# Order of projection tiles and of two weight loads in a hybrid decoder block

### What does this kernel compute?

```python
mod = (silu(c) @ w_ada + b_ada)                    # w_ada: 2048 x 12288
sh1, sc1, g1, sh2, sc2, g2 = jnp.split(mod, 6, axis=-1)
h = rms_norm(x, norm1_w) * (1.0 + sc1) + sh1
q, k, v, g, u = jnp.split(h @ w_in, ...)           # w_in: 2048 x 5120, 1024 columns each
ret_out = silu(g) * head_group_norm(retention(rotary(q), rotary(k), v), ret_norm_w)
ssm_g = gelu(s5_scan(u, ...))                      # 64 groups, state of 64
ssm_out = ssm_g * sigmoid(ssm_g @ w_glu + b_glu)
x = x + g1 * (concatenate([ret_out, ssm_out]) @ w_out)
h = rms_norm(x, norm2_w) * (1.0 + sc2) + sh2
gate, up = jnp.split(h @ w_gate_up, 2, axis=-1)    # 2048 x 11264
x = x + g2 * ((silu(gate) * up) @ w_down)
return rms_norm(x, final_norm_w)
```

### What was edited?

In `PROJ` the tiles A 10, A 11 and A 12 stand behind 3, 8 and 13 tiles of U's second half, where they stood behind 4, 10 and 16; A 12, which stood behind the last U tile, now has three U tiles after it. In `LOADS` the loads of A 11 and A 12 stand behind U 19 and U 24 (before: U 20 and U 26), and that of KV 2 behind U 29 (before: KV 12). At the end of the mixer GpSimd issues the load of WO 0 ahead of WO 1. The work, the slots of the ring and the order within a slot are the same.

```diff
--- before.py
+++ after.py
@@ -309,7 +309,7 @@
 
 
 PROJ = (run("U", 0, 16) + run("A", 8, 1) + run("KV", 0, 6) + run("A", 9, 1) + run("KV", 6, 6)
-        + run("U", 16, 4) + run("A", 10, 1) + run("U", 20, 6) + run("A", 11, 1) + run("U", 26, 6) + run("A", 12, 1)
+        + run("U", 16, 3) + run("A", 10, 1) + run("U", 19, 5) + run("A", 11, 1) + run("U", 24, 5) + run("A", 12, 1) + run("U", 29, 3)
         + run("KV", 12, 10) + run("A", 13, 1) + run("KV", 22, 5) + run("A", 14, 1) + run("KV", 27, 5) + run("A", 15, 1)
         + run("QK", 0, 8) + run("VG", 0, 4) + run("A", 16, 1) + run("VG", 4, 4) + run("A", 17, 1) + run("GLU", 0, 16) + run("A", 18, 1)
         + run("QK", 8, 8) + run("A", 19, 1) + run("VG", 8, 8) + run("A", 20, 1) + run("QK", 16, 8) + run("A", 21, 1)
@@ -401,8 +401,8 @@
 
 
 
-LOADS = {("A", 8): [("A", 9), ("KV", 1)], ("KV", 6): [("U", 1)], ("KV", 8): [("A", 10)], ("U", 20): [("A", 11)], ("U", 26): [("A", 12)],
-         ("KV", 12): [("KV", 2)], ("KV", 16): [("A", 13)], ("KV", 18): [("KV", 3)], ("KV", 22): [("A", 14)], ("KV", 24): [("QK", 0)], ("KV", 27): [("A", 15)]}
+LOADS = {("A", 8): [("A", 9), ("KV", 1)], ("KV", 6): [("U", 1)], ("KV", 8): [("A", 10)], ("U", 19): [("A", 11)], ("U", 24): [("A", 12)],
+         ("U", 29): [("KV", 2)], ("KV", 16): [("A", 13)], ("KV", 18): [("KV", 3)], ("KV", 22): [("A", 14)], ("KV", 24): [("QK", 0)], ("KV", 27): [("A", 15)]}
 
 PIECES = [(b, 128 * b, min(512, 1024 - 128 * b)) for b in range(8)] + [(b, 128 * b + 512, 512 - 128 * b) for b in range(4)]
 POFF = [sum(1024 - 128 * x for x in range(b)) for b in range(8)]
@@ -701,7 +701,7 @@
         elif h == 2:
             load("A", 22); load("QK", 3)
             load("A", 23); load("VG", 3)
-    load("WO", 1); load("WO", 0)
+    load("WO", 0); load("WO", 1)
     gate(3, 0); gate(3, 1)
 
     e.wait_ge(s.d_xres[7], 16)
```

### What did one profiled run look like?

How to read it: one execution, slowest core, us unless ns; L and a number is a source line. 1 busy time by engine, 2 the same in 40 slices (tenths; PEclk the granted TensorE clock), 3 DMA queues, 4 the chain that set the end, 5 groups by cost and what they waited for, 6 DMA issues and landing times.

```text
span 1919.1 us, 24550 instructions; the slowest of 8 cores (1885.0 to 1919.1 us)
## 1 busy us (share of the span) xinstructions
PE 1766.4 (92%) x8880; PEld 851.2 (44%) x8880; DVE 696.2 (36%) x1306; ACT 408.7 (21%) x727; POOL 326.1 (17%) x463
## 2 busy tenths in 40 slices
PE   2467999989999999979989999999999999999996
PEld 0233554544444554535544444444444444444442
DVE  6775457457523432423631111133110001331148
ACT  3234535435412112110440000000000000000012
POOL 6640046246410221310000000000000000000000
PEclk9658999999999999989989999999999999999998
DMA  9999866638897767683075434322284433312633
GB/s 203 201 205 224 159 121 117 133 61 153 161 202 128 143 127 123 127 220 62 17 127 108 84 69 85 66 55 45 42 148 85 87 67 66 68 32 44 114 85 154
DMA packets 42245, 216.85 MB, mean 113 GB/s; under 512 B 19600, under 2 KB 19728, under 8 KB 24720
## 3 DMA queue, kind: packets, MB, share of 16 engines
q0 software_dynamic: 17024, 177.79, 50.3%
q1 hardware_dynamic: 25104, 37.50, 5.8%
HBM read 360.57 MB, written 13.11 MB: 195 GB/s over the span
## 4 chain that ended last, share of the span: by engine, by line
PE 82%; DMA 7%; DVE 5%; SPq 3%; issue 2%; ACT 1%; POOL 0%; DVEq 0%; ACTq 0%; POOLq 0%
PE bank L1129 30%; PE bank L1144 15%; PE bank L1072 6%; PE bank L956 6%; PE bank L833 5%; PE bank L756 5%; PE bank L964 4%; PE bank L841 4%; SPq L464 3%; DMA ring<-w_ada 2%; DMA ring<-w_out 2%; DMA wgu<-w_gu 2%; PE bank L1028 1%; PE bank L1008 1%; DMA T<-ks 1%
## 5 line engine op out<-in xcount | busy, mean ns | idle before, releaser
L1129 PE MATMUL bank<-h2T,wgu 128*128 128x512 bf16 x2816 | 613.2, 381 | 4.2 <-DMA wgu<-w_gu 4.2
L1129 PEld LDWEIGHTS bank<-h2T,wgu 128*128 128x128 bf16 x2816 | 276.6, 98 | 340.1 <-issue 11.0
L1821 DVE TENSOR_TENSOR act<-bank,sgb 128x512 bf16<-128x512 f32 x88 | 60.9, 692 | 552.2 <-PE bank L1129 552.2
L1144 PE MATMUL bank<-wd,act 128*128 128x512 bf16 x1152 | 249.0, 379 | 0.0
L1407 ACT ACTIVATE sgb<-bank 128x512 bf16<-128x512 f32 x88 | 52.5, 597 | 803.6 <-PE bank L1129 803.6
L1144 PEld LDWEIGHTS bank<-wd,act 128*128 128x128 bf16 x1152 | 112.7, 98 | 135.9
L713 POOL DMA_DIRECT2D wgu<-w_gu x44 | 23.2, 528 | 763.8 <-PE bank L1129 676.6
L756 PE MATMUL bank<-ring,crep 128*128 128x512 bf16 x384 | 102.0, 426 | 40.1 <-DMA ring<-w_ada 40.1
L1828 DVE TENSOR_TENSOR dt<-bank,g2bc 128x512 f32<-128x512 f32 x96 | 66.4, 691 | 175.4 <-PE bank L1144 173.7
L841 PE MATMUL bank<-ring,hp 128*128 128x512 bf16 x512 | 119.8, 388 | 6.5 <-DMA ring<-w_kv 6.5
L964 PE MATMUL bank<-ring,hm 128*128 128x512 bf16 x512 | 115.1, 379 | 0.0
(11 more groups left out here) (214 smaller groups left out, 1785.0 us busy)
## 6 DMA issues: line engine op xcount, KB each, us to landing
ring<-w_ada POOLq DMA_DIRECT2D x24, 2048.0 KB, 17.5
wgu<-w_gu POOLq DMA_DIRECT2D x44, 1024.0 KB, 8.7
wd<-w_dn POOLq DMA_DIRECT2D x8, 2304.0 KB, 17.9
xs<-xp POOLq DMA_DIRECT2D x8, 1024.0 KB, 35.2
ring<-w_kv POOLq DMA_DIRECT2D x4, 2048.0 KB, 23.9
ring<-w_qk POOLq DMA_DIRECT2D x4, 2048.0 KB, 24.9
ring<-w_vg POOLq DMA_DIRECT2D x4, 2048.0 KB, 24.4
ring<-w_out POOLq DMA_DIRECT2D x4, 2048.0 KB, 17.3
```

The costliest lines, as they stand in the source:

```text
L1129: ins = e.matmul(t.b[i % 8][:], t.wgu[f % 3][:, j, kc, :], t.h2T[kc][:, g * 512:(g + 1) * 512], start=(kc == 0), stop=(kc == 15))
L1144: ins = e.matmul(t.b[i % 8][:], t.act[fi][:, tt * 128:(tt + 1) * 128], w[:, fi, :], start=(fi == 0), stop=(fi == n - 1))
L1821: e.tensor_tensor(t.act[q // 2][:, (q % 2) * 512:(q % 2) * 512 + 512], t.b[ffn_index(part, 2 * q + 1) % 8][:], t.sgb[k % 2][:], op=ALU.mul ...
```

### How long did it take before?

| What | Value |
|---|---|
| median of 3 runs (all) | 1917.09 us (1914.65, 1917.09, 2217.08) |
| time of the profiled execution | 1920.37 us |
| its span on the slowest core (core 4) | 1919.1 us |
| spans of all cores | 1885.0 to 1919.1 us |
| mean granted TensorE clock of core 4 | 0.957 of full speed |
| PE busy | 1766.4 us (92%) |
| DVE, ACT, POOL busy | 696.2, 408.7, 326.1 us |
| share of PE in the chain that ended last | 82% |
| share of DMA in it | 7% |
| PE busy from 324 to 391 us (A 10 to A 12 among U tiles) | 67.0 us of 67 |
| PE busy from 391 to 416 us (KV tiles 12 to 15) | 18.50 us of 25 |
| PE busy from 793 to 840 us (VG's last tiles, first WO tile) | 39.81 us of 47 |
| median from issue to landing, w_ada and w_out | 17.5 and 17.3 us |

### Did it help?

Run time went down by 0.61%.

The changed kernel takes 1905.47 us (median), beside 1918.46 us for the kernel before, run alongside it; the ratio is 0.9939, 95% interval 0.9927 to 0.9950, so 11.7 us (9.6 to 14.0) less. The profiled execution took 1909.59 us; its slowest core is core 6 with a span of 1908.5 us, the others 1878.4 to 1905.6 us.

The account below looks back on a forecast made before the run. The prediction took PE to bound the kernel, through its idle time and low clock after it. About 19 us gained from KV 2 and WO 0, less about 6 us of cost, gave 13 us: 1904 us, between 1893 and 1916.

Parts of the forecast that it names:

- WO 0 ahead of WO 1 ends its wait: At the first WO tile: WO 0, no longer sharing WO 1's transfer, lands over 7.2 us sooner; with low clock, 10.0 us gained.
- the low clock behind it: After PE's wait for WO 0: the tile of 16 matmuls runs slower, adding about 2.8 us to the 7.2 us wait.
- KV 2's wait goes: In the KV stage: KV 2 loaded behind U 29, seven tiles covering its 14.87 us load; 9.3 us gained, low clock included.
- The A tiles wait instead: In U's second half: shorter gaps before A 11 and A 12 bring new load waits and low clock; cost about 6 us.
- 1 us for U 31's copy: At KV 12, now directly after U 31: it first needs ACT's copy of U 31, some 1 us that A 12 used to hide.
- How much cover the loads lost: A 11 and A 12, issue to use: 19.5 and 20.6 us minus one 3.45 us tile or more leaves 15 to 17 us.
- the part of the S5 chain: In the slower case: the S5 chain, which caught up during the KV 2 wait, takes back half of that wait's gain.
- the way to the other side: A 10 to A 12 loads 4 to 5 us late each, low clock behind, S5 chain taking back gain: about 1922 us.
- the prediction's sum for that part: For the A tile order and its loads without the WO swap: KV 2's gain of 9.3 us less about 6 us cost.

### Why was the prediction right, and where its terms were off?

The time fell because PE no longer stands idle for two weight blocks. In the kernel before the slowest core waited 6.5 us for KV 2 and 7.2 us for WO 0; in the changed one no core waits for either. Part of what KV 2's wait gave back is spent on new waits at the A tiles, whose loads now have less time between issue and use. The prediction said so, and put the sum at 13 us less, 1904 us; measured were 11.7 us less (9.6 to 14.0) and 1905.47 us. Step by step:

**WO 0 ahead of WO 1 ends its wait: right; whether its 10.0 us were right the runs leave open.** With that swap alone the kernel took 1911.45 us beside 1918.54, 7.3 us less (1.9 to 12.5). Before, the stretch from the first QK tile to the first WO tile took 314.2 to 321.5 us depending on the core; with the swap all eight take 314.2, so the slowest loses 7.3 us of it, the whole wait. The moment of issue is the same with or without the swap: on the slowest core the two loads, issued one right behind the other, start 31.9 us before PE is ready for the first WO tile in the kernel before (795.59 us) and 31.7 us before it in the changed one (794.47 us). So what decides is which block stands first in GpSimd's queue, not when it is issued. Standing second, WO 0 landed 38.4 us after its issue. The two took a median of 30.2 us from issue to landing there, where w_out's four loads have 17.3: eight loads of x of 1 MB from SyncE's queue were under way too. The Trainium skill (DMA: Bandwidth & Descriptors, "Issuing engines are not separate DMA queues") says that transfers started by different engines run on the same 16 DMA engines and interleave; these landing times agree.

To the 7.2 us of wait the prediction added 2.8 us for the low clock behind it, taken from the KV tile of 6.29 us where others take 3.45. On the core that was profiled as the slowest it was there: the first 14 WO matmuls took 6.06 us at a granted clock of 0.52 of full speed, beside 3.02 after, and the stretch from the first WO tile to the feed-forward part took 145.5 us, beside 142.4 after; wait and low clock together are 10.4 us. On the five other cores that had waited 2.4 to 6.9 us the same 14 matmuls took 4.8 to 4.9 us by the timelines, where cores that do not wait take 3.2, some 1.7 us more (granted clock 0.64 on the two that had waited longest), and the stretch (141.6 to 142.1 us) does not show it beside the 140.4 to 142.4 us of the changed kernel. With the new tile order alone, and WO 1 still ahead, five cores wait 2.0 to 6.5 us for WO 0; the matmuls took 5.8 to 6.1 us on three of them and the stretch 145.0 to 145.6. So the term was there, about 3 us on some cores and 1.7 us or less on the others, and 7.3 us (1.9 to 12.5) for the whole does not rule 10.0 out.

**KV 2's wait goes: right.** 9.3 us were predicted. The stretch from KV tile 12 to the first QK tile fell from 120.0 to 111.3 us in the mean over the cores, 8.7 us, and by 8.4 us from slowest core to slowest core. In the profiles of the other runs it took 120.9 us where KV 2 is loaded late and 110.5 to 113.5 us where it is loaded early.

**The A tiles wait instead: right in kind, and at A 11 and A 12.** Predicted were about 6 us in all: 0 to 1 us of waiting at A 11, 3 us at A 12, 1 to 2 us of low clock behind them, perhaps 1 us at A 10, and 1 us for U 31's copy; added up, these are 6 to 8 us. On the slowest core after, A 11 waited 2.06 us, A 12 2.34 us, and the first S5 step behind the last U tile 1.03 us for that copy; A 12 then took 5.30 us for 16 matmuls, at a granted clock of 0.68, so at the lower of its two levels, 1.2 GHz, for part of them, while A 11 took the usual 3.6 at a granted clock of 1.00. The Trainium skill (TensorE: Matmul & The Clock Gate, Part 1) has these two levels, 1.2 and 2.4 GHz, and ties the lower one to idle time; the tile behind the 2.34 us wait agrees, the one behind the 2.06 us wait shows nothing of it. A 10 waited for its load on no core of the changed kernel, so that 1 us was too much. The stretch from A 8 to KV 12 grew by 4.7 us in the mean and by 7.9 us from slowest core to slowest core (142.8 to 150.7); with the tile order alone it grew by 2.4 us in the mean.

**How much cover the loads lost: the size was nearly right, the reason only in part.** The prediction took one U tile, 3.45 us or somewhat more, off the 19.5 and 20.6 us that the loads of A 11 and A 12 had from issue to use, and got 15 to 17 us for loads of about 15 us. Measured were 15.6 and 14.4 us, for loads of 17.5 and 16.6 us on the slowest core. What the prediction left out is where the issue stands in GpSimd's own program. For A 12 the time from the end of A 11 on PE to the point where PE needed A 12 shrank by only 1.5 us, from 21.0 to 19.5 us; the other 4.6 us were lost because the load stands behind the S5 step of U 24 and is issued 5.2 us after A 11 is done, where it was 0.5 us before. From the timelines of all eight cores, one execution each (us; cover is the time from issue to the point where PE would use the block if it had landed; delay is the time from the end of the slot's last tile to the issue):

| Order of the A tiles | A 11: delay, cover, wait | A 12: delay, cover, wait |
|---|---|---|
| before, gaps of six | 8.8, 19.4, none | 0.5, 20.5, none |
| six at A 11, five at A 12 | 8.8, 19.4, none | 0.5, 17.0 to 17.2, up to 0.65 |
| the change, gaps of five | 8.6, 15.5 to 15.6, up to 2.1 | 5.2, 14.2 to 14.4, up to 2.3 |
| gaps of four | 9.8, 9.6, 4.0 to 8.1 | 9.0, 9.3, 5.6 to 8.3 |

The less cover, the longer the wait. That this sets the price is shown by the run with gaps of four tiles where the change has five: the waits for w_ada at A 10 to A 12 became 10 to 20 us, the stretch grew by another 14.7 us, the KV stage gave none of it back (112.2 us beside 111.3), and the kernel took 1922.19 us beside 1920.41 for the kernel before, with the swap of the output weights in it. One tile less per gap thus takes back the whole gain, by the missing tile and the later issue together. How much the issue weighs is seen at A 12: with five tiles ahead of it and the load behind U 26, issued 0.5 us after A 11 was done, it waited 0.65 us at most, and with five tiles and the load behind U 24 up to 2.3 us. No run issued the loads earlier with the tiles as they are in the change. The gaps of four are, without the part of the S5 chain, the way to the other side that the prediction named, loads 4 to 5 us late at each A tile; the change stopped a tile short of it.

**The tile order alone is worth 5.6 us (1.3 to 10.0)**, measured without the swap (1913.18 us beside 1918.54); the prediction's sum for that part was 9.3 - 6 = 3.3 us, inside the interval. So neither part's sum, 10.0 and 3.3 us, is refuted and neither is confirmed closely, and that 13 us came so near to 11.7 is in part luck: within the cost the wait at A 11 was put too low, those at A 12 and A 10 too high. Which part is the larger can't be told: the intervals overlap.

**What stays open.** With gaps of six tiles at A 10 and A 11 and A 12 behind the 15th tile, the waits for w_ada before KV 12 fell to 0.7 us or less, but the ratio to the kernel before was 0.9928 (0.9903 to 0.9954) beside 0.9939 for the change: if there is a gain, it is too small to be told. What is left in the KV stage is a wait for T, an S5 matrix that SyncE loads in eight small pieces: the stretch took 104.5 us on the two cores of the changed kernel that waited for no transfer in it, and 111.7 to 116.0 us on the six that waited 3.5 to 5.5 us for T. The kernel before has this wait too, 4.1 to 6.1 us on seven cores. It is probably the next limit there; that was not tested.

### What carries over to other kernels?

When two blocks are issued together on one queue, put first the one that is used first: the order alone was worth 7.3 us here (1.9 to 12.5), with the moment of issue the same. When a block is moved to give another one's load more cover, count the time from issue to use that is left for every load in the slot, and look where the issue stands in the issuing engine's own program: 14.4 to 15.6 us against loads of about 17 us cost 2 us a tile on the slowest core, and with one tile less per gap and a later issue 9.3 to 9.6 us were left and the gain was gone. A time that is the slowest core's has to be read on all cores, since the same wait was 7.2 us on one and absent on another.

### What did the runs show of the hardware?

The same wait differs much between cores of one launch: the wait for WO 0 was 0 to 7.2 us in the kernel before, while the one core there that did not wait, and all eight with the swap, took 314.2 us from the first QK tile to the first WO tile. On the same core a wait of 2.06 us for w_ada was followed by a tile of 3.61 us at a granted clock of 1.00, and one of 2.34 us by a tile of 5.30 us at 0.68. Of two loads of 2 MB issued one right behind the other on GpSimd's queue, the second landed 38.4 us after its issue, and PE waited for it; with the order turned round the block that PE needs first was there in the 31.7 us that it had.
